# Feed-forward of a hybrid encoder step in groups of 4, 4, 4 and 5 row tiles instead of 6, 6 and 5

### What does this kernel compute?

```python
    x = x + jnp.concatenate([y_a, y_b], axis=-1) @ w_o
    h2 = rms_norm(x, norm2)
    x = x + (jax.nn.silu(h2 @ w_gate) * (h2 @ w_up)) @ w_down
    ...
y = rms_norm(x, final_norm)
```

### What was edited?

The groups become 4, 4, 4 and 5 tiles. Where a group has at most 512 rows, gate and up take all its rows in one pass of 512 columns, and slice c uses PSUM bank c (`pieces`); the group of five keeps two passes of 320 in the two banks. For these smaller groups the down products of the first two tiles are issued slice by slice: slice 0 of both tiles, then slice 1 of both. The waits are counted by bank and by group to suit (`hidden_uses`, `loads_of`), and some loops of row loads and splits run on for the last group, which is longer than the one ahead of it. All weights are read four times instead of three.

```diff
-GROUP = 6
+GROUP = 5
...
-    groups = [(g, min(GROUP, TILES - g)) for g in range(0, TILES, GROUP)]
+    groups = [(g, MACRO) for g in range(0, done, MACRO)] + [(done, TILES - done)]
...
+        def pieces(n, c):
+
+            return [(c, 0, n * P)] if n * P <= 512 else [(h, h * n * P // 2, n * P // 2) for h in range(2)]
+
+        def hidden_uses(c, h, gi):
+
+            return BLOCKS * sum(1 for _, n in groups[:gi] if (c, h) in [(c, x[0]) for x in pieces(n, c)])
...
+        def loads_of(t, gi):
+
+            return sum(1 for _, n in groups[:gi + 1] if t < n)
...
-                for t in range(n):
+                for t in range(max(n, n_next)):
                     if t < n_next:
                         split_mixed(gi + 1, g + n, t)
+                    if t >= n:
+                        continue
                     act_e.wait_ge(added[t], blocks_of(t, gi + 1))
                     factor(t, g + t + 1, fssum, flnv, frstd, fsquared, fln_done, frstd_ready)
...
-            def hidden(c, h, m, half, between=None):
-
-                cols = slice(h * half, (h + 1) * half)
-                before = (PER - 1, m) if c == 0 else (c - 1, m + 1)
-                past(silu_done[before[0]][h], before[1])
+            def hidden(c, h, lo, half, b, gi, n, between=None):
+
+                cols = slice(lo, lo + half)
+                if n * P <= 512:
+                    x, before = c, b + hidden_uses(c, h, gi)
...
+                past(silu_done[x][h], before)
...
-            def down(t, b, gi, n, m):
-                half = n * P // 2
-                if t >= 2:
-                    pe.wait_ge(added[t - 2], b + blocks_of(t - 2, gi) + 1)
-                else:
-
-                    past(added[last_in(t, n)], b + blocks_of(last_in(t, n), gi))
-                for c in range(PER):
-                    for h in range(2):
-                        if h * half < (t + 1) * P and (h + 1) * half > t * P:
-                            pe.wait_ge(act_lo_ready[c][h], m + 1)
+            def down(t, b, gi, n, chunks):
+                if 0 in chunks:
+                    if t >= 2:
+                        pe.wait_ge(added[t - 2], b + blocks_of(t - 2, gi) + 1)
+                    else:
+                        past(added[last_in(t, n)], b + blocks_of(last_in(t, n), gi))
+                for c in chunks:
+                    for h, lo, width in pieces(n, c):
+                        if lo < (t + 1) * P and lo + width > t * P:
+                            pe.wait_ge(act_lo_ready[c][h], b + hidden_uses(c, h, gi) + 1)
                 for a in range(NH):
-                    for c in range(PER):
+                    for c in chunks:
                         last = three(down_ps[t % 2][:, a, :], act_hi[:, c, t * P:(t + 1) * P],
                                      act_lo[:, c, t * P:(t + 1) * P], wd_hi[:, c, a * 512:(a + 1) * 512],
                                      wd_lo[:, c, a * 512:(a + 1) * 512], c == 0, c == PER - 1)
-                last.then_inc(down_done[t], 1)
+                if PER - 1 in chunks:
+                    last.then_inc(down_done[t], 1)
...
                         elif first and c == 0:
-                            pe.wait_ge(m_lo_ready, g + (-(-half // P) if h == 0 else n))
-                            hidden(c, h, m, half)
+                            pe.wait_ge(m_lo_ready, g + -(-(lo + half) // P))
+                            hidden(c, h, lo, half, b, gi, n)
...
                 pe.wait_ge(wd_lo_ready, m + 1)
-                for t in range(n):
-                    down(t, b, gi, n, m)
+                together = 2 if n * P <= 512 else 0
+                for c in range(PER):
+                    for t in range(together):
+                        down(t, b, gi, n, (c,))
+                for t in range(together, n):
+                    down(t, b, gi, n, range(PER))
```

More of the change, by code:

```diff
@@ L2064, in out_buffers @@
             ("ident", (P,), None, None),
-            ("gate_act", (2, GROUP * P // 2), "p (a b) -> p a b", None),
+            ("gate_act", (2, 512), "p (a b) -> p a b", None),
             ("mraw", (MIXED, KC, P), "p (a b c) -> p a b c", rc_at),
@@ L2070, in out_buffers @@
             ("y_out", (2, D_MODEL), "p (a b) -> p a b", None),
-            ("act", (2, GROUP * P // 2), "p (a b) -> p a b", None)):
+            ("act", (2, 512), "p (a b) -> p a b", None)):
         taken = taken if at is None else at
@@ L2115, in out_phase @@
     NH = D_MODEL // 512
-    groups = [(g, min(GROUP, TILES - g)) for g in range(0, TILES, GROUP)]
+    groups = [(g, MACRO) for g in range(0, done, MACRO)] + [(done, TILES - done)]
+    assert groups[-1][1] <= GROUP
     mixed_in = [g >= done for g, _ in groups]
@@ L2271, in _ @@
                         load_mixed(g + n + i)
-                for t in range(n + 1):
+                for t in range(max(n + 1, n_next - MIXED)):
                     if MIXED <= t + MIXED < n_next:
@@ L2279, in _ @@
                             sp.dma_start(acc[:, t - 1, :], x_tiles[g + n + t - 1]).then_inc(x_loaded[t - 1], 16)
+                for t in range(n, n_next):
+                    sp.dma_start(acc[:, t, :], x_tiles[g + n + t]).then_inc(x_loaded[t], 16)
                 for q in range(2, QUARTERS if n_next and mixed_in[gi + 1] else 0):
@@ L2305, in split_rows, with hidden @@
                 act_e.activation(wd_hi[:], wdraw[:], ACT.Copy).then_inc(wd_hi_ready, 1)
[L2307 to L2313, removed]
+            def hidden(c, b, gi, n):
+                for h, lo, width in pieces(n, c):
+                    m = b + hidden_uses(c, h, gi)
+                    act_e.wait_ge(gate_done[c][h], m + 1)
+                    act_e.activation(gate_act[:, h, 0:width], gate_ps[h][:, 0:width], ACT.Silu)\
+                         .then_inc(silu_done[c][h], 1)
+                    act_e.wait_ge(act_ready[c][h], m + 1)
+                    act_e.activation(act_hi[:, c, lo:lo + width], act[:, h, 0:width], ACT.Copy)\
+                         .then_inc(act_hi_ready[c][h], 1)
             def split_mixed(gi, g, t):
@@ L2365, in block_of @@
                     m = b + gi * BLOCKS
-                    hidden(0, 0, m, half)
-                    hidden(0, 1, m, half)
-                    if ahead:
[L2369 to L2373, removed]
+                    for c in range(PER):
+                        hidden(c, b, gi, n)
+                        if ahead:
+                            h = pieces(n, c)[-1][0]
+                            split_columns(c, uses(m, gi) + 1, up_done[c][h], b + hidden_uses(c, h, gi) + 1)
+                    if ahead:
                         if not (isinstance(b, int) and b == BLOCKS - 1):
@@ L2400, in split_rows, with hidden @@
                 dve.tensor_tensor(wd_lo[:], wdraw[:], wd_hi[:].bitcast(F32), ALU.subtract).then_inc(wd_lo_ready, 1)
[L2402 to L2411, removed]
+            def hidden(c, b, gi, n):
+                for h, lo, width in pieces(n, c):
+                    m = b + hidden_uses(c, h, gi)
+                    dve.wait_ge(silu_done[c][h], m + 1)
+                    dve.wait_ge(up_done[c][h], m + 1)
+                    dve.tensor_tensor(act[:, h, 0:width], up_ps[h][:, 0:width], gate_act[:, h, 0:width], ALU.mult)\
+                       .then_inc(act_ready[c][h], 1)
+                    dve.wait_ge(act_hi_ready[c][h], m + 1)
+                    dve.wait_ge(act_ready[c][h], m + 1)
+                    dve.tensor_tensor(act_lo[:, c, lo:lo + width], act[:, h, 0:width],
+                                      act_hi[:, c, lo:lo + width].bitcast(F32), ALU.subtract)\
+                       .then_inc(act_lo_ready[c][h], 1)
             def add_tile(t, m, gi=None):
                 if gi is not None and not mixed_in[gi]:
-                    dve.wait_ge(x_loaded[t], 16 * (gi + 1))
+                    dve.wait_ge(x_loaded[t], 16 * loads_of(t, gi))
                 dve.wait_ge(down_done[t], m + 1)
@@ L2423, in block_of @@
                 m = b + gi * BLOCKS
-                half = n * P // 2
-                hidden(0, 0, m, half)
-                hidden(0, 1, m, half)
+                hidden(0, b, gi, n)
                 if ahead:
                     split_columns(0, uses(m, gi) + 1)
-                hidden(1, 0, m, half)
-                hidden(1, 1, m, half)
+                hidden(1, b, gi, n)
                 if isinstance(b, int) and b == BLOCKS - 1:
@@ L2530, in past @@
                     pe.wait_ge(semaphore, count)
-            def hidden(c, h, m, half, between=None):
-                cols = slice(h * half, (h + 1) * half)
-                before = (PER - 1, m) if c == 0 else (c - 1, m + 1)
-                past(silu_done[before[0]][h], before[1])
+            def hidden(c, h, lo, half, b, gi, n, between=None):
+                cols = slice(lo, lo + half)
+                if n * P <= 512:
+                    x, before = c, b + hidden_uses(c, h, gi)
+                elif isinstance(b, int) and b == 0 and c == 0:
```

(30 more changed lines are left out.)

### What did one profiled run look like?

How to read it: one execution, slowest core, us unless ns; L and a number is a source line. 1 busy time by engine, 2 the same in 40 slices (tenths; PEclk the granted TensorE clock), 3 DMA queues, 4 the chain that set the end, 5 groups by cost and what they waited for, 6 DMA issues and landing times.

```text
span 2881.0 us, 39674 instructions
## 1 busy us (share of the span) xinstructions
PE 2796.5 (97%) x15928; PEld 2527.0 (88%) x15928; DVE 1473.1 (51%) x2151; ACT 1000.4 (35%) x1634; POOL 21.9 (1%) x59
## 2 busy tenths in 40 slices
PE   8999999999999999879999999999999999999998
PEld 7878888888888787779999998999999999999998
DVE  4666667766677556543333435433333445444343
ACT  3326556554655545422112113212112133222222
POOL 2000000000000000000000000000000000000000
PEclk9999999999999999989999999999999999999999
DMA  8355434434443484651222223421222242222220
GB/s 292 102 162 163 121 114 146 122 120 121 134 141 103 172 133 168 197 186 59 59 72 58 73 58 121 142 58 58 63 68 58 80 139 88 87 74 73 73 73 37
DMA packets 361875, 314.72 MB, mean 109 GB/s; under 512 B 15653, under 2 KB 315762, under 8 KB 359714
## 3 DMA queue, kind: packets, MB, share of 16 engines
q1 hardware_dynamic: 361762, 313.20, 36.5%
HBM read 254.80 MB, written 58.36 MB: 109 GB/s over the span
## 4 chain that ended last, share of the span: by engine, by line
PE 55%; DVE 1%; ACT 1%; issue 0%; DVEq 0%; POOL 0%; ACTq 0%; POOLq 0%
PE gate_ps L2524 6%; PE gate_ps L2526 6%; PE gate_ps L2525 6%; PE up_ps L2525 6%; PE up_ps L2526 6%; PE up_ps L2524 6%; PE down_ps L2525 6%; PE down_ps L2526 6%; PE down_ps L2524 6%; DVE w_in_sb L2518 0%; ACT h_hi L2320 0%; ACT w_hi L2301 0%; DVE w_in_sb L2419 0%; DVE h_lo L2441 0%; DVE w_in_sb L2463 0%
## 5 line engine op out<-in xcount | busy, mean ns | idle before, releaser
L1584 PE MATMUL pr_p<-hT_hi_p,w_hi_p 128*128 128x512 f32 x992 | 423.4, 427 | 6.8 <-DVE hT_lo_p L1050 4.5
L1586 PE MATMUL pr_p<-hT_hi_p,w_lo_p 128*128 128x512 f32 x992 | 393.1, 396 | 0.0
L1585 PE MATMUL pr_p<-hT_lo_p,w_hi_p 128*128 128x512 f32 x992 | 391.5, 395 | 0.0
L2405 DVE TENSOR_TENSOR w_in_sb<-up_ps,w_in_sb 128x384 f32<-128x384 f32 (+1 forms) x132 | 70.7, 536 | 605.4 <-PE up_ps L2526 605.4
L2524 PE MATMUL gate_ps<-h_hi,w_hi 128*128 128x384 f32 (+1 forms) x1056 | 346.3, 328 | 17.1 <-DVE w_lo L2395 14.4
L2526 PE MATMUL gate_ps<-h_hi,w_lo 128*128 128x384 f32 (+1 forms) x1056 | 345.8, 327 | 0.0
L2525 PE MATMUL gate_ps<-h_lo,w_hi 128*128 128x384 f32 (+1 forms) x1056 | 345.7, 327 | 0.0
L2524 PE MATMUL up_ps<-h_hi,w_hi 128*128 128x384 f32 (+1 forms) x1056 | 344.0, 326 | 0.0
L2525 PE MATMUL up_ps<-h_lo,w_hi 128*128 128x384 f32 (+1 forms) x1056 | 343.9, 326 | 0.0
L2526 PE MATMUL up_ps<-h_hi,w_lo 128*128 128x384 f32 (+1 forms) x1056 | 343.9, 326 | 0.0
L2419 DVE TENSOR_TENSOR w_in_sb<-down_ps,w_in_sb 128x1024 f32<-128x1024 f32 x187 | 228.7, 1223 | 183.1 <-PE down_ps L2526 182.2
(11 more groups left out here) (366 smaller groups left out, 4418.7 us busy)
## 6 DMA issues: line engine op xcount, KB each, us to landing
w_in_sb<-in_w_in SPq DMA_DIRECT2D x100, 512.0 KB, 4.3
w_in_sb<-in_w_gate SPq DMA_DIRECT2D x66, 512.0 KB, 4.0
w_in_sb<-in_w_up SPq DMA_DIRECT2D x66, 512.0 KB, 5.2
w_in_sb<-in_w_down SPq DMA_DIRECT2D x33, 1024.0 KB, 4.9
stream_tiles<-w_in_sb SPq DMA_DIRECT2D x96, 256.0 KB, 2.5
w_in_sb<-stream_tiles SPq DMA_DIRECT2D x16, 1280.0 KB, 7.6
w_in_sb<-mixed_tiles SPq DMA_DIRECT2D x29, 512.0 KB, 5.1
out<-w_in_sb SPq DMA_DIRECT2D x21, 512.0 KB, 3.6
```

The costliest lines, as they stand in the source:

```text
L1584: pe.matmul(out, w_h, x_h, start=start, stop=False)
L1585: pe.matmul(out, w_h, x_l, start=False, stop=False)
L1586: return pe.matmul(out, w_l, x_h, start=False, stop=stop)
L2405: dve.tensor_tensor(act[:, h, 0:half], up_ps[h][:, 0:half], gate_act[:, h, 0:half], ALU.mult)\
```

### How long did it take before?

| | before |
|---|---|
| median of 3 runs | 2887.7 us (2887.26 to 2891.52) |
| the profiled execution's own time | 2882.68 us |
| its span in the profile | 2881.0 us |
| TensorE matmul (PE) busy | 2796.5 us, 97% of the span |
| TensorE weight load (PEld) busy | 2527.0 us, 88% |
| VectorE (DVE) busy | 1473.1 us, 51% |
| ScalarE (ACT) busy | 1000.4 us, 35% |
| PE busy between 1299 and 2344 us (most of the two groups of six) | 1042.27 of 1045.00 us |
| DMA busy share in that stretch | 0.24 |
| first gate matmul of the feed-forward | starts at 1244.6 us |
| PE's waits between 1760 and 1830 us (the end of the first group) | 1.1 us |

### What was predicted before the run?

The prediction took TensorE to bound the feed-forward and summed -13.6 + 3.3 + 9.9 + 6.6 = +6.2 us, giving 2894 us, range 2884 to 2904; chances: faster 0.10, same 0.38, slower 0.52.

### Did it help?

Change in run time: +0.32%.

The changed kernel takes 2897.73 us (median of 20 runs, 2889.75 to 2901.75) against 2887.87 us for the kernel before, run beside it (20 runs). The ratio is 1.0032, 95% interval [1.0025, 1.0039]: slower by about 9.3 us [7.2, 11.3] by the ratio; the two medians lie 9.9 us apart.

The account below looks back on a forecast made before the run.

Parts of the forecast that it names:

- gate and up in 3168 passes, not 4224: Feed-forward gate and up matmuls: same columns, but 1056 fixed shares of 0.013 us go, -13.6 us.
- first pass needs four split tiles: Start of the feed-forward: the opening gate pass needs four split row tiles, not three, +3.3 us.
- two boundaries between groups of four: Between groups of four: TensorE idles 5.5 us, twice, less the 1.1 us lost before, +9.9 us.
- third tile waits for the first one's addition: In each of 33 blocks, six matmuls and the drain cover the 1.22 us addition; some 0.2 us each, +6.6 us.
- PE's pace sets the end: Feed-forward: TensorE is busy 1042.3 of 1045.0 us, so only its own pace and new idle time move the end.
- the two rows that it names: Matmul starts before the change: gate or up of 384 columns every 0.174 us, down of 512 every 0.228 us.
- the fourth reading of the weights hides: Weight transfers: streaming the weights once more should hide, as DMA was 24% busy; no time added.

### Why was the prediction right, and which term was short?

The main cause: the wide passes save about 14 us, and three new waits of TensorE, which came with the smaller groups, cost some 27 us by the starts of matmuls, so that the kernel went from 2887.87 to 2897.73 us. With two of the waits all but gone and the third, at the start, cut by 2.2 of its 3.4 us (half of one addition was left out of the sum for this) it took 2872.62 us, 0.9946 of before [0.9928, 0.9965].

In the table, a difference in the last column is taken from the ratios to the kernel before, times 2888 us. The two columns of measurements are net of what the kernel before lost at the same place, where nothing else is said.

| term | forecast, us | by the starts of matmuls, us | by a run |
|---|---|---|---|
| gate and up in 3168 passes, not 4224 | -13.6 | -14.1 | -15.6 against before, with most of the new waits gone |
| first pass needs four split tiles | +3.3 | +3.4 | not timed alone |
| two boundaries between groups of four | +9.9 | +13.8 (15.4 in all) | -13.6 against the changed kernel, when closed (to set beside the 15.4) |
| third tile waits for the first one's addition | +6.6 | +9.6 | -7.8 against the changed kernel, when the addition is halved in 30 of 33 blocks |
| boundary to the output projection | 0 | -1.5 | not timed |
| sum | +6.2 | +11.2 | +9.3 in all |

- That PE's pace sets the end, and that a matmul pays a fixed share besides its columns, was right. Starts lie 0.120 us apart at 256 columns (with the same groups but two half passes), 0.1733 at 384 and 0.2267 at 512: 0.0533 us for each 128 columns, which leaves 0.0134 us at any width. So 4224 x 0.1733 - 3168 x 0.2267 = 14 us. (The forecast's share of 0.013 us is right, but does not come out of the two rows that it names: 0.174 and 0.228 us leave 0.011, and 11.3 us of gain.) The 15.6 us of the run agree with 14: some 3 us of waits that the kernel before had at its own boundaries were gone there too, and 2 us of the new waits stayed. With the same groups and passes of 256, the kernel took 1.0093 of before: the grouping loses unless the passes widen.
- The start, where the first gate pass now needs four split row tiles and not three, was right to 0.1 us (+3.3 forecast): the wait in front of it went from 14.4 to 17.8 us, because the fourth row tile was split behind both slices of weights (on VectorE it ran from 1248.94, behind 4.49 us of weight splits). With it moved ahead of the second slice of weights the wait was 15.6 us.
- The boundary between groups of four is the term that was most short. There TensorE must wait until VectorE has split the next group's four row tiles between the old group's last additions. The forecast of 5.5 us idle at each was met (5.45 us at both), by taking the old row of additions and splits and shifting it. What it left out is the price behind the gap: the first 8 and 13 matmuls then started 0.43 us apart and not 0.227, 1.8 and 2.7 us more. Of 10.9 + 4.5 = 15.4 us, about 1.6 us had been lost at the old boundary too (the forecast took 1.1). With both boundaries closed (the next group's tiles split ahead of the old group's final norm, two more store buffers, and the weights of the next group's second block asked for first) the kernel took 2885.01 us, 0.9985 of before, 13.6 us less than the changed kernel.
- In each block the third tile's down product waits for the first tile's addition, since they share a PSUM buffer. This wait was named rightly and priced low: 0.2 us in each block was forecast, 0.23 to 0.32 us came. The addition of 1.22 us plus the drain ahead of it outlasts the six matmuls (1.37 us) that are left between the first tile's end and the third tile's start; and a start behind a wait is followed by a second late start (0.34 us and not 0.227), which the forecast did not hold. With half of that addition left out in 30 of the 33 blocks both late starts went from them, and the kernel took 2890.7 us, 1.0005 of before. Another order of the down products was not run.
- That the fourth reading of the weights hides was right for the blocks: gate and up kept their 0.227 us, and no wait for weights stood in any block of the changed kernel. It was not right to leave it at that for what a repair can win: once the gap at the boundary was closed and VectorE no longer waited for stores, the weights of the next group's second block, queued behind four stores and four row loads, held up ScalarE for 9.13 us and PE for 3.3 us in the block behind it.
- In the forecast's favour there was one term it had not: the boundary ahead of the output projection lost 1.0 us after, 2.5 us before; TensorE waits there for one addition where it had waited for three.

The terms read from starts add up to 11.2 us and the runs to 9.3 us [7.2, 11.3] (0.0025 to 0.0039 of 2888 us), so the sum is as close as the runs can tell. The forecast of 6.2 us lies below that interval. The boundary and the addition were short by 7 us together, and 2 us of that came back by luck, from the gain and from the boundary to the output projection; the range of 10 us to either side held the rest. The two profiled executions are 13.0 us apart; of these, about 2 us lie in the phase ahead of the feed-forward, where both kernels do the same, and are spread between runs, not the change.

### What carries over to other kernels?

Fewer and wider matmuls save their fixed share only where the work between them still covers what follows: count, for each wait, how much TensorE work stands behind the producer before and after a regrouping, because the fill (all four tiles, not three), the exchange of two buffers (six matmuls, not twelve) and the group's end all shrink with the group. Price a gap with the half-rate matmuls behind it. And do not call a boundary repaired when its gap closes: look one block further on, since here it moved from VectorE's splits at the boundary to a weight load, queued behind stores and row loads, before it was gone.

### What did the runs show of the hardware?

- The clock follows the gap. Behind gaps of 5.45 us in front of a gate pass, and of 4.25, 4.79, 3.44 and 4.10 us in front of a down product when the gap had been moved there, matmuls of 512 columns started 0.43 us apart for 1.7 to 2.7 us of loss. In the down products three matmuls still went at the full pace first. Where the gap was gone the same matmuls started 0.227 us apart from the second on. In the changed kernel the granted clock is 1.00 of full speed from 1600 to 1614 us, ahead of the first gap, 0.50 from 1620.2 to 1623.7 us, while the slow matmuls run, and 1.00 again from 1624 us; with the boundary closed it is 1.00 throughout. So the matmuls went at the lower of its two levels, 1.2 and not 2.4 GHz.
- The Trainium skill, page "TensorE: Matmul & The Clock Gate", section "Back-to-back issue gap", gives N / 1.2 ns for the cold gap between two matmuls of N columns, 427 ns at 512: the 0.43 us of these rows agree. For the warm gap it gives N / 2.4 + 2.5 ns, 215.8 ns at 512, for the isolated gap, and about 131 ns for pairs of weight load and matmul. Here, with a weight load ahead of every matmul, it is 226.7 ns at 512, a fixed share of 13.4 ns; the measurement decides.
- A start that waits 0.12 us for an addition is followed by a second one that is 0.11 us late (0.34 us where 0.227 is the pace); behind a first wait of 0.20 us it is 0.11 us as well. The view of waits has no line for it, since the record of the matmul ahead reaches past it or nearly so. In this kernel 9.6 us were hidden in that way; only the distance between starts shows them.
